# A two-layer hybrid backbone step: a softmax sum divided out after the value product, layer norm's mean and deviation folded into its two row operations, and a gate row copied by ScalarE

## What was changed

Branch D: the first exponentials are no longer divided by their sum; the second ones get the factor -lambda times first sum over second sum, and the head values are multiplied with the reciprocal of the first sum as they leave PSUM, where they were copied before. Layer norm: the operation that subtracted the mean and multiplied with the inverse deviation is gone; the gain's operation subtracts the mean, the bias's multiplies with the inverse deviation. First residual: the gate row is copied out of PSUM by ScalarE into memory of branches A and B, and VectorE multiplies with that copy; the second residual's gate row is still copied by VectorE.

```diff
+        def gate_row(s, t, hf):
+            o = lay[s % 2]
+            return (o.yA, o.yB)[hf][:, local(t), :]
...
                 def head(t):
-                    if t == ts[0]:
-                        yield "out", s, 0, t
-
+                    for hf in range(2):
+                        yield "out", s, hf, t
+                        copy_out(("bc", s, t, "g1", hf), gate_row(s, t, hf))
+                        if hf or t != ts[0]:
+                            continue
                         if s:
                             wait_filled(act, "sc", s - 1, tiles(s - 1)[-1], 3)
...
                 inv_sqrt(1, aggr[:, 0, 1:2])
-                step(v.tensor_scalar(xt, xt, aggr[:, 0, 0:1], rs[:, 0:1], ALU.subtract, ALU.mult))
-
-            def scaled(s, t, name, op):
+
+            def centred(s, t, name):
 
                 for hf in range(2):
                     cols = slice(hf * 512, (hf + 1) * 512)
                     src = wait_filled(v, "bc", s, t, name, hf)
-                    empties(v, v.tensor_tensor(x[:, t, cols], x[:, t, cols], src, op), "bc", s, t, name, hf)
+                    empties(v, v.scalar_tensor_tensor(out=x[:, t, cols], in0=x[:, t, cols], scalar=aggr[:, 0, 0:1],
+                                                      in1=src, op0=ALU.subtract, op1=ALU.mult), "bc", s, t, name, hf)
+
+            def shifted(s, t, name):
+
+                for hf in range(2):
+                    cols = slice(hf * 512, (hf + 1) * 512)
+                    src = wait_filled(v, "bc", s, t, name, hf)
+                    empties(v, v.scalar_tensor_tensor(out=x[:, t, cols], in0=x[:, t, cols], scalar=rs[:, 0:1],
+                                                      in1=src, op0=ALU.mult, op1=ALU.add), "bc", s, t, name, hf)
 
             def residual(s, t, out, name, hf):
 
 
                 cols = slice(hf * 512, (hf + 1) * 512)
-                src = wait_filled(v, "bc", s, t, name, hf)
-                empties(v, v.tensor_copy(g_row, src), "bc", s, t, name, hf)
-                step(v.tensor_tensor(out, out, g_row, ALU.mult))
+                if name == "g1":
+
+                    wait_emptied(v, "bc", s, t, name, hf)
+                    gate = gate_row(s, t, hf)
+                else:
+                    src = wait_filled(v, "bc", s, t, name, hf)
+                    empties(v, v.tensor_copy(g_row, src), "bc", s, t, name, hf)
+                    gate = g_row
+                step(v.tensor_tensor(out, out, gate, ALU.mult))
...
-                        r = rsum[:, 0:2]
-                        step(v.reciprocal(r, sums[:, 2 * u:2 * u + 2]))
-                        step(v.tensor_tensor(r[:, 1:2], r[:, 1:2], neg_lam, ALU.mult))
+
+                        r = rsum[:, 8:9]
+                        step(v.reciprocal(r, sums[:, 2 * u + 1:2 * u + 2]))
+                        step(v.scalar_tensor_tensor(out=r, in0=r, scalar=neg_lam, in1=sums[:, 2 * u:2 * u + 1],
+                                                    op0=ALU.mult, op1=ALU.mult))
                         p0, p1 = pr[:, (2 * u) % 6, 0:nk], pr[:, (2 * u + 1) % 6, 0:nk]
-                        step(v.tensor_scalar(p0, p0, r[:, 0:1], None, ALU.mult))
-                        step(v.scalar_tensor_tensor(out=p0, in0=p1, scalar=r[:, 1:2], in1=p0, op0=ALU.mult,
-                                                    op1=ALU.add))
+                        step(v.scalar_tensor_tensor(out=p0, in0=p1, scalar=r, in1=p0, op0=ALU.mult, op1=ALU.add))
...
-                        empties(v, v.tensor_copy(o.yD[:, local(t), :], bank[ATTENTION_BANK]), "oD", s, t)
+                        first = 2 * DH * local(t)
+                        step(v.reciprocal(rsum[:, 0:DH], sums[:, first:first + 2 * DH:2]))
+                        empties(v, v.tensor_tensor(o.yD[:, local(t), :].rearrange("p (h d) -> p h d", h=DH),
+                                                   bank[ATTENTION_BANK].rearrange("p (h d) -> p h d", h=DH),
+                                                   bc(rsum[:, 0:DH], [P, DH, DV], 2), ALU.mult), "oD", s, t)
...
                     standardize(x[:, t, :])
-                    scaled(s, t, "ln_g0", ALU.mult)
+                    centred(s, t, "ln_g0")
                     yield "norm", s, t, 1
-                    scaled(s, t, "ln_b0", ALU.add)
+                    shifted(s, t, "ln_b0")
```

More of the change, by code:

```diff
@@ L2428, in ends @@
                     yield "f", s, t, 2
-                    scaled(s, t, "ln_g1", ALU.mult)
-                    scaled(s, t, "ln_b1", ALU.add)
+                    centred(s, t, "ln_g1")
+                    shifted(s, t, "ln_b1")
                     v.sem_inc(sem("x_final"), 1)
```

## The program it belongs to

```python
def layer_norm(x, g, b):
    xf = x.astype(F32)
    mu = jnp.mean(xf, axis=-1, keepdims=True)
    var = jnp.mean(jnp.square(xf - mu), axis=-1, keepdims=True)
    return ((xf - mu) * lax.rsqrt(var + EPS) * g + b).astype(x.dtype)
...
    def one(qblk):                                   # in diff_attend
        s = jnp.einsum('bqhjd,bkhjd->bhjqk', qblk, k).astype(F32) * scale
        p = jax.nn.softmax(s, axis=-1)
        a = (p[:, :, 0] - lam * p[:, :, 1]).astype(v.dtype)
        return jnp.einsum('bhqk,bkhe->bqhe', a, v)
...
    yd = (rms_norm(yd, lp['diff_gn']) * (1.0 - lam_init)).reshape(B, T, BRANCH_WIDTH)
    y = merge_branches((ya, yb, yc, yd), gates, lp['w_branch'], lp['w_out'])
    x = layer_norm(ALPHA * x + g1 * y, lp['ln_g'][0], lp['ln_b'][0])
    h2 = x * (1.0 + sc2) + sh2
    f = peer_ffn(h2, lp['peer_wq'], lp['peer_keys'], lp['peer_u'], lp['peer_v'])
    x = layer_norm(ALPHA * x + g2 * f, lp['ln_g'][1], lp['ln_b'][1])
```

## The kernel as it stood

| what | us |
| --- | --- |
| median of three runs | 3366.01 |
| lowest and highest run | 3361.25, 3372.74 |
| span of the profiled execution | 3369.6 |
| TensorE busy | 2549.3 (76%) |
| VectorE busy | 1871.7 (56%) |
| GpSimd busy (issue of gathers) | 1651.1 (49%) |
| ScalarE busy | 477.0 (14%) |

### Its profile

The page is one execution under the profiler, slowest core; times in us unless marked ns, Lnnn a source line. Parts: engine busy times, 40 slices in busy tenths (PEclk is TensorE's granted clock), DMA queues, the critical chain, the costliest instruction groups (busy, mean ns, idle before and its releaser), DMA issues.

```text
span 3369.6 us, 40257 instructions
## 1 busy us (share of the span) xinstructions
PE 2549.3 (76%) x14508; PEld 1612.1 (48%) x14508; DVE 1871.7 (56%) x4856; ACT 477.0 (14%) x1270; POOL 1651.1 (49%) x1540
## 2 busy tenths in 40 slices
PE   7998799599987877877653879858998732666187
PEld 6797567468665756634010138646865530000011
DVE  1332868844276667573469247884318788645701
ACT  2422222321100222100000001232110010000000
POOL 0000247532443444345777763753245467777775
PEclk8899889799998888987667989989999776866599
DMA  9766899888998997889999987978899899999897
GB/s 356 291 235 245 349 392 386 297 298 347 395 383 328 379 407 303 325 340 383 408 349 399 409 321 282 395 289 327 350 394 388 327 386 366 406 408 408 330 409 313
DMA packets 280562, 1187.84 MB, mean 353 GB/s; under 512 B 33145, under 2 KB 36249, under 8 KB 235309
## 3 DMA queue, kind: packets, MB, share of 16 engines
q0 software_dynamic: 221184, 805.40, 61.9%
q1 hardware_dynamic: 51576, 369.79, 27.9%
q10 hardware_dynamic: 7604, 10.08, 0.8%
HBM read 1181.18 MB, written 3.94 MB: 352 GB/s over the span
## 4 chain that ended last, share of the span: by engine, by line
PE 38%; POOL 23%; DVE 17%; DMA 11%; issue 9%; ACT 2%; ACTq 0%; DVEq 0%; SPq 0%; POOLq 0%
POOL rows L2460 23%; PE bank L1084 8%; PE bank L1061 8%; DMA rows<-in_peer_u,picked 6%; PE bank L1357 4%; DVE rows L2391 4%; PE bank L1087 4%; PE bank L1399 3%; DMA rows<-in_peer_v,picked 3%; PE bank L1331 3%; DMA ring<-in_blocks 1%; PE bank L1008 1%; PE bank L1050 1%; PE bank L1018 1%; PE bank L1364 1%
## 5 line engine op out<-in xcount | busy, mean ns | idle before, releaser
L2460 POOL DMA_INDIRECT rows<-in_peer_u,picked x768 | 908.9, 1183 | 1035.3 <-DVE picked L2391 444.8
L2391 DVE CUSTOM_DVE_ANT_0 rows<-rows,h 128x1024 f32<-128x1024 f32 x768 | 920.4, 1224 | 499.4 <-DMA rows<-in_peer_u,picked 483.4
L2460 POOL DMA_INDIRECT rows<-in_peer_v,picked x768 | 742.1, 966 | 655.6 <-PE bank L1399 435.1
L1399 PE MATMUL bank<-rows,spread 128*32 128x512 f32 x3072 | 768.9, 692 | 250.9 <-DMA rows<-in_peer_v,picked 231.0
L1399 PEld LDWEIGHTS bank<-rows,spread 128*32 128x32 f32 x3072 | 107.7, 116 | 829.2 <-DMA rows<-in_peer_v,picked 678.3
L1061 PE MATMUL bank<-ring,hT 128*128 128x256 f32 x1920 | 462.6, 401 | 15.3 <-ACT hT L1495 8.9
L1061 PEld LDWEIGHTS bank<-ring,hT 128*128 128x128 f32 x1920 | 382.3, 203 | 75.6 <-ACT hT L1495 9.8
L1084 PEld LDWEIGHTS bank<-hT,ring 128*128 128x128 f32 x2944 | 359.7, 199 | 71.9 <-issue 71.0
L1084 PE MATMUL bank<-hT,ring 128*128 128x128 f32 x2944 | 381.2, 285 | 15.9 <-issue 10.7
L2032 DVE TENSOR_TENSOR arena<-bank,arena 128x128 f32<-128x128 f32 x192 | 55.9, 291 | 347.0 <-ACT arena L1553 340.0
L1459 ACT COPY arena<-bank 128x256 f32<-128x256 f32 (+3 forms) x314 | 122.0, 389 | 532.1 <-PE bank L1061 250.0
(11 more groups left out here) (252 smaller groups left out, 2271.1 us busy)
## 6 DMA issues: line engine op xcount, KB each, us to landing
ring<-in_blocks SPq DMA_DIRECT2D x326, 1024.0 KB, 8.7
rows<-in_blocks SPq DMA_DIRECT2D x22, 1024.0 KB, 8.0
rows<-in_peer_u,picked POOLq DMA_INDIRECT x768, 7.4
rows<-in_peer_v,picked POOLq DMA_INDIRECT x768, 7.5
arena<-in_keys ACTq DMA_DIRECT2D x4, 1024.0 KB, 8.5
out<-x SPq DMA_DIRECT2D x3, 512.0 KB, 7.1
states<-in_states ACTq DMA_DIRECT2D x2, 520.0 KB, 7.2
x<-in_x_sample SPq DMA_DIRECT2D x1, 1024.0 KB, 20.1
```

Of the source, the lines that this page charges most:

```text
L1399: last = pe.matmul(bank[EXPERT_BANKS[hf]][at:at + 32, :], spread_w[:, w0:w0 + 32], r[:, hf * 512:(hf + 1) * 512], start=c == 0, stop=c == 31)
L2391: row_used(v.tensor_tensor_reduce(out=r, in0=r, in1=h2[:, local(t), :], scale=1.0, scalar=0.0, op0=ALU.mult, op1=ALU.add, accum_out=act2[: ...
L2460: g.indirect_dma_start(row[m % ROWS], None, flat[kind], bass.IndirectOffsetOnAxis(ap=at, axis=0))\
```

## Forecast, written ahead of the run

No single engine bounds the run: VectorE's chained operations at norms, rows with VectorE and buffers beside the gathers, gathers and TensorE elsewhere. Norms 5, gate perhaps 1, branch D 3 us: 9 us off, giving 3357 us, range 3345 to 3369.

## Timing with the edit

The edit hardly moved the run time (-0.46%).

| | median us | range us |
| --- | --- | --- |
| before, seven runs | 3365.28 | 3361.25 to 3372.74 |
| after, seven runs | 3351.17 | 3339.07 to 3361.03 |

The ratio is 0.9954, with a 95% interval of 0.9931 to 0.9976: the change takes 8 to 23 us off. Both intervals hold 8 to 14 us. In that later series 35 executions of the kernel before ran from 3344.72 to 3389.44 us, so the difference of two single spans (3369.6 us in the profile before, 3359.2 in the one after) says nothing here; the traces are read in stretches that hold the same work.

What follows compares the result with a forecast made beforehand.

Steps and rivals of the forecast that it cites:

- Branch D: Latent units lose 8.1 us, context about 2; beside the gathers part only lengthens waits for rows: 3 us counted.
- The gate row: First residual's gate copy moved to ScalarE: nothing gained where the path is bare, perhaps 1 us where VectorE is busy.
- The norms' operation: Layer norm loses twelve operations of 0.82 us, 9.9 us in all, with fused forms costing no more: 5 us counted.
- Six norms: Context's two first, last latent tile's first in either layer, expert norm between layers, last one: bare in the chain, 5 us.
- The way to the slower side: ScalarE stops for the gate's matmul, delaying keys' load and expert-sum factors in each stage: about 3380 us; slower had 0.10.

Runs made afterwards that it cites:

- that later series: The whole change timed again against the kernel before, beside the follow-up experiments, twelve runs: 3359.95 against 3366.58 us, ratio 0.9978.

## Review

### Why the prediction was right in its direction and size, and where its steps missed

**The main cause** is that branch D's latent units lose 0.5 us each on VectorE, whose time is on the path there. In the kernel before, the chain of waits that ended last, followed back from the end of the execution, runs through VectorE's combination in 14 of the 16 units, and the gain is shown three times. The two stretches of the trace that hold these units, one in each layer and 135.6 us together, are 4.7 us shorter in the traces that have branch D's part, and the two groups of traces do not meet. With 19.7 us of work added to these units the kernel took 16 us longer (9 to 23). And the whole change was 6.4 us faster than the same change without branch D's part (twelve runs each, by their means, 95% interval 2 to 11).

The norms' share is argued and not shown. There are twelve norms, two for each tile and layer, and the operation that the change removes stood in the chain at eight. From the chains 5.3 us are worked out for it, as an estimate: six norms shorter by 0.6 us and two by 0.85. With 26.2 us added to the norms the kernel took 20 us longer (12 to 27), where the chain gives 17.5. But no total shows a gain: the norms' part alone measured 3369.65 us against 3368.83, and the whole change 3359.95 against 3360.55 without that part. By their means the two comparisons together make it 0.3 us slower, with 4 us either way. The gate row gives at most 2.5 us by the traces. With 4.7 to 6.4 us for branch D and none to 4 for the norms that is 5 to 13 us in all, where 14 and 7 us were measured in two series (intervals 8 to 23 and 1 to 14); how much of it is the norms' stays open.

**Branch D was put too low.** All of its part was counted at 3 us, because some of what VectorE wins beside the gathers would only lengthen waits for rows. Such waits did grow, but only from 0.9 to 2.6 us in the mean. In these units VectorE goes from one operation to the next: from 591.6 to 612 us its timeline before shows idle time only in steps of 0.18 or 0.19 us, ahead of a row's product, and in the whole of the first layer's units, 68.5 us, it waited once for a row, 1.07 us. One unit's combination, before, then after:

```profile
608.37 0.17 DVE L2178 RECIPROCAL small<-small 128x2 f32<-128x2 f32 x1
608.57 0.16 DVE L2179 TENSOR_TENSOR small<-small,pars 128x1 f32<-128x1 f32 x1
608.76 0.60 DVE L2181 TENSOR_SCALAR work<-work,small 128x384 f32<-128x384 f32 x1
609.40 0.62 DVE L2182 SCALAR_TENSOR_TENSOR work<-work,small 128x384 f32<-128x384 f32 x1
610.20 1.23 DVE L2391 CUSTOM_DVE_ANT_0 rows<-rows,h 128x1024 f32<-128x1024 f32 x1 [0.18 <-DVE work L2182]
```

```profile
603.90 0.16 DVE L2199 RECIPROCAL small<-small 128x1 f32<-128x1 f32 x1
604.10 0.22 DVE L2200 SCALAR_TENSOR_TENSOR small<-small,pars 128x1 f32<-128x1 f32 x1
604.36 0.62 DVE L2203 SCALAR_TENSOR_TENSOR work<-work,small 128x384 f32<-128x384 f32 x1
605.16 1.23 DVE L2415 CUSTOM_DVE_ANT_0 rows<-rows,h 128x1024 f32<-128x1024 f32 x1 [0.18 <-DVE work L2203]
```

From the reciprocal to the end of the combination a latent unit's operations took 24.98 us in sixteen units before and 17.14 after. Of the 6.9 us that fall in the two stretches, seven units in each, 4.7 are seen as shorter stretches. In the trace with branch D's part alone, where VectorE waited for no row, the stretches are 7.1 us shorter than the mean without it. The context's eight units lost 2.1 us more, and in the first stage none of it counted: with branch D's part alone TensorE lay as far behind the kernel before ahead of those units as behind their last combination (0.59 and 0.60 us).

**The norms' operation was put too high, and two norms were left out.** The fused forms were priced by an operation of the same shape at 687 ns, so that each norm would win the whole 0.82 us. That operation's scalar is a constant. With the mean or the deviation read from memory it takes 747 ns, so four of them give back 0.24 us and a norm wins 0.6. Six norms were counted as waited for, and those six are the ones whose fused operations stand in the chain of the kernel after. But at two more, the second norm of the first latent tile in either layer, the removed operation itself stood in the chain ahead of a row's product. Six at 0.6 and two at 0.85 come to the same 5 us as six at 0.82: two errors met. Whether these 5 us reached the end is what the totals leave in doubt.

**The gate row was put about right.** Nothing was expected where the path is bare and 1 us where VectorE is busy. With the copy alone the kernel measured 0.9999 (0.9977 to 1.0021), and the traces show 0.1 us at ten halves and 0.73 at two.

**The way to the slower side did not come.** ScalarE's stop for the gate's matmul was the feared cost. With the copy alone, which has that stop, the kernel was at most 0.21% slower by the interval's end: 7 us stay possible, the 14 us that were feared do not.

**The number.** A sum of 9 us off was predicted, and 14 and 7 us were measured. That the sum holds is in part luck, as branch D's term was too low, while the norms' came out of two errors and may not have been reached. The chances were nearly even between a gain over 0.3% and one within it, and the two series, 0.46% and 0.22%, fall on either side.

### What to carry to other kernels

A fused operation is priced by one of the same shape and the same kind of scalar: a value per partition read from memory cost 60 ns more than a constant here. Whether an engine's freed time counts is read from whether its operations stand back to back in that stretch, and can be tested by adding work there, which at some three times the size shows what its removal can't. But added work counted more fully here than removed work. In branch D's latent units 16.9 of 17.2 us added showed as longer stretches (in one trace), and of 6.9 us removed 4.7 showed as shorter ones, while VectorE's waits for rows grew by 1.7. Where one execution differs from the next by 10 us, hold equal stretches of several traces against one another: two groups that don't meet say more than two totals.

### What the runs showed of the hardware

A scalar read from memory has a price on VectorE in every form seen: fused on 512 columns 747 ns against 686 with a constant, on one column 219 against 159, and on 1024 columns with two such scalars 816 against 694 with a constant. The Trainium skill (VectorE: DVE Perf Modes, "Scalar operands") names these two kinds of scalar, a constant in the instruction and one value per partition; the traces put the difference between them at 60 ns, in either size.

The same multiplication of 128x384 by a scalar from memory took 0.42 us in some units and 0.60 in others. With a constant it took 0.36 us in most, which is the same 60 ns under the shorter one. What sets the longer one was not tried.

An arithmetic operation on one column, without such a scalar, takes 153 to 163 ns in the groups by shape (a product of two columns 159, a reciprocal 163). The Trainium skill (VectorE: DVE Perf Modes, "Side-by-side: where the cycles go for N=2048 bf16") has a start of about 150 cycles at 0.96 GHz for an instruction, 156 ns as an estimate from it, and the traces agree.
